# One transformer layer on one core: waits at the seams of attention split by token half and bank, three late activation blocks of Down spread over 18 units, and the first two units reordered

**Profiler page.** The page is one execution under the profiler, slowest core; times in us unless marked ns, Lnnn a source line. Parts: engine busy times, 40 slices in busy tenths (PEclk is TensorE's granted clock), DMA queues, the critical chain, the costliest instruction groups (busy, mean ns, idle before and its releaser), DMA issues.

```text
span 2405.5 us, 28712 instructions
## 1 busy us (share of the span) xinstructions
PE 2393.3 (99%) x10921; PEld 1983.5 (82%) x10921; DVE 1838.9 (76%) x2233; ACT 1390.4 (58%) x1680; POOL 0.4 (0%) x5
## 2 busy tenths in 40 slices
PE   9999999999999999999999999999999999999999
PEld 7888888878888877888888888888888888788887
DVE  6889899797986666657656788558888987896855
ACT  6666666664555665454455555356666666655553
POOL 0000000000000000000000000000000000000000
PEclk9999999999999999999999999999999999999999
DMA  7776767656656654666634666567676767565664
GB/s 244 208 232 193 236 201 224 203 176 212 202 182 193 183 155 135 193 183 183 192 115 131 201 195 198 190 182 209 199 224 205 216 214 219 171 213 193 206 194 165
DMA packets 231284, 467.05 MB, mean 194 GB/s; under 512 B 52649, under 2 KB 54641, under 8 KB 231153
## 3 DMA queue, kind: packets, MB, share of 16 engines
q1 hardware_dynamic: 230704, 464.96, 63.2%
q10 hardware_dynamic: 448, 0.34, 0.0%
HBM read 453.70 MB, written 2.10 MB: 189 GB/s over the span
## 4 chain that ended last, share of the span: by engine, by line
PE 96%; DVE 3%; ACT 0%; issue 0%; DMA 0%; SPq 0%; ACTq 0%
PE ps L467 38%; PE ps L487 12%; PE ps L489 12%; PE ps L488 12%; PE ps L589 6%; PE ps L591 6%; PE ps L590 6%; PE ps L663 1%; PE ps L679 1%; DVE wl L1390 1%; PE ps L505 1%; PE ps L690 1%; PE ps L813 0%; DVE TL_d L1501 0%; PE ps L497 0%
## 5 line engine op out<-in xcount | busy, mean ns | idle before, releaser
L1390 DVE TENSOR_TENSOR wl<-raw,wh 128x1024 fp32r<-128x1024 f32 x773 | 934.3, 1221 | 462.8 <-ACT wh L953 458.1
L953 ACT ACTIVATE wh<-raw 128x1024 fp32r<-128x1024 f32 x773 | 810.2, 1056 | 688.2 <-PE ps L467 387.3
L487 PE MATMUL ps<-wh,hT 128*128 128x512 f32 x1160 | 453.9, 391 | 2.0 <-DVE hT L1410 1.3
L489 PE MATMUL ps<-wh,hT 128*128 128x512 f32 x1160 | 451.5, 389 | 0.0
L488 PE MATMUL ps<-wl,hT 128*128 128x512 f32 x1160 | 451.4, 389 | 0.0
L467 PE MATMUL ps<-wh,hT 128*128 128x512 f32 (+1 forms) x1536 | 415.0, 388 | 1.2 <-DVE om L1659 1.0
L467 PEld LDWEIGHTS ps<-wh,hT 128*128 128x128 f32 x1536 | 283.5, 188 | 57.5 <-issue 1.2
L487 PEld LDWEIGHTS ps<-wh,hT 128*128 128x128 f32 x1160 | 217.8, 188 | 47.1 <-DVE hT L1410 1.6
L489 PEld LDWEIGHTS ps<-wh,hT 128*128 128x128 f32 x1160 | 217.8, 188 | 45.6
L488 PEld LDWEIGHTS ps<-wl,hT 128*128 128x128 f32 x1160 | 217.9, 188 | 44.4
L467 PE MATMUL ps<-wl,hT 128*128 128x512 f32 (+1 forms) x768 | 234.6, 387 | 0.0
(11 more groups left out here) (318 smaller groups left out, 3099.5 us busy)
## 6 DMA issues: line engine op xcount, KB each, us to landing
raw<-in_w_in SPq DMA_DIRECT2D x208, 512.0 KB, 3.7
raw<-in_w_gate SPq DMA_DIRECT2D x176, 512.0 KB, 4.0
raw<-in_w_up SPq DMA_DIRECT2D x176, 512.0 KB, 4.6
raw<-in_w_down SPq DMA_DIRECT2D x176, 512.0 KB, 4.5
raw<-in_w_o SPq DMA_DIRECT2D x32, 512.0 KB, 4.4
raw<-in_w_ple_gate SPq DMA_DIRECT2D x32, 512.0 KB, 4.4
raw<-in_w_br_mla SPq DMA_DIRECT2D x16, 512.0 KB, 4.0
raw<-in_w_br_dil SPq DMA_DIRECT2D x16, 512.0 KB, 4.2
```

The source lines that it names most:

```text
L487: pe.matmul(ps[:, b0 + t, :], xh, wh[:, s, c], start=first, stop=False)
L489: mm = pe.matmul(ps[:, b0 + t, :], xl, wh[:, s, c], start=False, stop=last)
L953: act.activation(wh[:, j % SLOTS, :], raw[:, j % SLOTS, :], ACT.Copy).then_inc(hi_ready, 1)
L1390: dve.tensor_tensor(wl[:, j % SLOTS, :], raw[:, j % SLOTS, :], wh[:, j % SLOTS, :].bitcast(F32), ALU.subtract).then_inc(lo_ready, 1)
```

**Starting point.**

| | before |
|---|---|
| time, median of 3 runs | 2408.36 us (2407.91 to 2410.57) |
| profiled execution, its own time | 2407.3 us |
| its span in the trace | 2405.5 us |
| TensorE matmul busy | 2393.3 us (99%), 10921 matmuls |
| VectorE busy | 1838.9 us (76%) |
| ScalarE busy | 1390.4 us (58%) |
| granted TensorE clock, mean | 0.999 |
| DMA | 467.05 MB, mean 194 GB/s |
| chain that ended last | TensorE 96%, VectorE 3% |

**Computes.**

```python
x = x + 0.5 * swiglu(rmsnorm(x, g_ffn1), w1_gate, w1_up, w1_down)      # (silu(h@wg) * (h@wu)) @ wd, D_FF = 5632
h = rmsnorm(x, g_mix)
proj = h @ w_in
# A: latent attention, 8 heads, causal; q and kv from low-rank latents, QK-norm, rotary
cq = rmsnorm(proj[..., OFF_CQ:OFF_CKV], g_cq);  q = cq @ w_uq
ckv = rmsnorm(proj[..., OFF_CKV:OFF_KR], g_ckv); kv = ckv @ w_ukv
o_mla = causal_block_attention(q, k, v)
# B: three dilated window groups, 8 heads of 128 each, merged by their softmax denominators
for g, (win, dil) in enumerate(DIL_GROUPS):
    o, m, l = dilated_window_attention(qg, kg, vg, dil, win // dil)
gates = sigmoid(proj[..., OFF_GATE:])
merged = gates[0] * (o_mla @ w_br_mla) + gates[1] * (o_dil @ w_br_dil)
x = x + merged @ w_o
x = x + 0.5 * swiglu(rmsnorm(x, g_ffn2), w2_gate, w2_up, w2_down)
x = x + sigmoid(rmsnorm(x, g_ple) @ w_ple_gate) * (p @ w_ple_proj)
```

**Patch.** There are four parts. In the head, ScalarE and VectorE no longer split unit 0 before the first activations, and ScalarE copies unit 0 in two halves with a semaphore for the first one; TensorE runs the first two units in another order (`first_unit`): the products that need only `wh` first, then the transposes that stood ahead of the units, then those with `wl`. In Down, the three activation blocks that are left over from gate and up (forms, high parts and low parts) are placed at other unit numbers, up to 18 instead of 10. The V tiles are written in four pieces, one for each token half and bank, ScalarE taking the first bank and VectorE the second of each half, with the order of the halves turned round for the last group. The wait for the last low part of the first attention's output moves from before the key projection of the dilated groups to behind the first token half of its first unit, and the V tile waits are split by half in the same way.

```diff
@@ -201,7 +201,7 @@
 
         raw_in = [sem(f"raw_in{j}") for j in range(SLOTS)]
         hi_ready, lo_ready = sem("hi_ready"), sem("lo_ready")
-        unit_done = sem("unit_done")
+        unit_done, first_hi = sem("unit_done"), sem("first_hi")
         x_first, x_in = sem("x_first"), [sem(f"x_in{j}") for j in range(4)]
         ident_in, row1_in, rows_in, consts_in, gains_in, p_in = (
             sem(n) for n in ("ident_in", "row1_in", "rows_in", "consts_in", "gains_in", "p_in"))
@@ -222,9 +222,9 @@
         mla_sq, mla_var, mla_dev, mla_inv, mla_scaled, q_rotated, mla_ready, mla_turned, rT_q, rT_k, nT_even, nT_odd = (
             sem(n) for n in ("mla_sq", "mla_var", "mla_dev", "mla_inv", "mla_scaled", "q_rotated", "mla_ready",
                              "mla_turned", "rT_q", "rT_k", "nT_even", "nT_odd"))
-        dil_tok, dil_sq, dil_ss, dil_var, dil_dev, dil_ready, dil_turned, dil_T, dil_v = (
+        dil_tok, dil_sq, dil_ss, dil_var, dil_dev, dil_ready, dil_turned, dil_T, v_left, v_right = (
             sem(n) for n in ("dil_tok", "dil_sq", "dil_ss", "dil_var", "dil_dev", "dil_ready", "dil_turned",
-                             "dil_T", "dil_v"))
+                             "dil_T", "v_left", "v_right"))
         score_done, masked, exp_done, prob_ready, prob_turned, pT_ready, pv_done, o_hi, o_lo = (
             sem(n) for n in ("score_done", "masked", "exp_done", "prob_ready", "prob_turned", "pT_ready",
                              "pv_done", "o_hi", "o_lo"))
@@ -290,6 +290,7 @@
             return [(r // 2 * len(DOWN_PAIRS) + q, q, p) for q, p in enumerate(DOWN_PAIRS) if p // 2 == c]
 
         CHUNK_HIGHS = (4, 5, 6, 8, 9, 10, 12, 13)
+        LATE_FORMS, LATE_HIGHS, LATE_RESTS = (0, 6, 14), (2, 8, 16), (5, 10, 18)
 
         def left_blocks(K, k):
 
@@ -467,10 +468,12 @@
                         mm = pe.matmul(ps[:, b0 + 2 * t + m, 0:e - c], a, w[:, s, c:e], start=first, stop=last)
                 return mm
 
-            def wide_unit(n, j, k, hi, lo, b0, width, K):
+            def wide_unit(n, j, k, hi, lo, b0, width, K, second=None):
 
                 pe.wait_ge(lo_ready, n + 1)
                 for t in range(T):
+                    if t and second:
+                        second()
                     mm = wide_tile(j, t, k, hi, lo, b0, width, K)
                 mm.then_inc(unit_done, 1)
 
@@ -489,6 +492,29 @@
                         mm = pe.matmul(ps[:, b0 + t, :], xl, wh[:, s, c], start=False, stop=last)
                 mm.then_inc(unit_done, 1)
 
+            def first_unit(j):
+
+                for kk in range(2):
+                    if j == 0 and kk == 0:
+                        pe.wait_ge(first_hi, 1)
+                    else:
+                        pe.wait_ge(hi_ready, j + 1)
+                    k = 2 * j + kk
+                    for t in range(T):
+                        for a in (hTh, hTl):
+                            pe.matmul(ps[:, t, :], a[:, k, t * P:(t + 1) * P], wh[:, j, kk * BANK:(kk + 1) * BANK],
+                                      start=(k == 0 and a is hTh), stop=False)
+                    if j == kk:
+                        pe.wait_ge(x_in[j], 16)
+                        turn(res, (LEFT[1:2], LEFT[2:4])[j], 5 + j)
+                pe.wait_ge(lo_ready, j + 1)
+                for kk in range(2):
+                    k = 2 * j + kk
+                    for t in range(T):
+                        mm = pe.matmul(ps[:, t, :], hTh[:, k, t * P:(t + 1) * P], wl[:, j, kk * BANK:(kk + 1) * BANK],
+                                       start=False, stop=False)
+                mm.then_inc(unit_done, 1)
+
             def turn_blocks(src, b0, done):
 
                 for c in range(BANK // P):
@@ -524,16 +550,16 @@
             def gate_up(u0, f):
                 r = 2 * f
                 for j in range(KD // 2):
-                    if f == 0 and j == 1:
-                        pe.wait_ge(x_in[1], 16)
-                        turn(res, LEFT[2:4], 6)
                     entry(r, j)
                     pe.wait_ge(tr_lo, 2 * PAIRS[r] + 2 * j + 2)
                     if f == 0 and j == KD // 2 - 1:
                         pe.wait_ge(rows_in, 16 * 7)
                         n = 3 * KD + NG + 2
                         pe.transpose(ps[:, 7, 0:n], grow_rest[:, :], ident[0:n, 0:n]).then_inc(gains_turned, 1)
-                    square_unit(u0 + j, j, 2 * j, hTh, hTl, 0, KD)
+                    if f == 0 and j < 2:
+                        first_unit(j)
+                    else:
+                        square_unit(u0 + j, j, 2 * j, hTh, hTl, 0, KD)
                 pe.wait_ge(gcol_ready, 2)
                 for j in range(KD // 2):
                     square_unit(u0 + KD // 2 + j, j, 2 * j, hTh, hTl, 4, KD)
@@ -706,9 +732,6 @@
             pe.transpose(ps[:, 2, 0:KD], grow_1[:, :], ident[0:KD, 0:KD]).then_inc(gains_turned, 1)
             for _ in range(WARM // 2):
                 pe.matmul(ps[:, 3, 0:P], ones[:, :], ones[:, :], start=True, stop=True)
-            pe.wait_ge(x_in[0], 16)
-            turn(res, LEFT[1:2], 5)
-
 
             gate_up(U_GU1, 0)
             pe.wait_ge(sig_ready, T * FFN_TURNS)
@@ -730,7 +753,8 @@
             pe.wait_ge(tr_lo, 2 * C_PAIRS + NG)
             for h in range(2):
                 if h:
-                    pe.wait_ge(dil_v, 2)
+                    pe.wait_ge(v_left, 2)
+                    pe.wait_ge(v_right, 2)
                 for k in range(LQ // P):
                     wide_unit(U_UQ + h * (LQ // P) + k, k, k, cTh, cTl, 4 * h, HQ, LQ // P)
             ch, cl = cTh[:, LQ // P:NG, :], cTl[:, LQ // P:NG, :]
@@ -793,8 +817,9 @@
 
             def first_q(u):
                 if u == 0:
-                    pe.wait_ge(dil_v, 4)
-                wide_unit(U_QK + u, u, u, hTh, hTl, 0, UNIT, KD)
+                    pe.wait_ge(v_left, 4)
+                wide_unit(U_QK + u, u, u, hTh, hTl, 0, UNIT, KD,
+                          (lambda: pe.wait_ge(v_right, 4)) if u == 0 else None)
 
             assert len(items) == KD
             attention(0, mla_scores, mla_values, 1, prob_m, pT_m, 4, 5, 6, first_q)
@@ -812,9 +837,11 @@
                                 c0 = (4 - 4 * a) * BANK + h * S + t * P
                                 mm = pe.transpose(flat[:, c0:c0 + P], tok[:, t, h * HD:(h + 1) * HD], ident[:, :])
                         mm.then_inc(dil_turned, 1)
-                    wide_unit(u0 + k, k, k, hTh, hTl, 4 * a, UNIT, KD)
-
-            pe.wait_ge(o_lo, len(items))
+                    wide_unit(u0 + k, k, k, hTh, hTl, 4 * a, UNIT, KD,
+                              (lambda: pe.wait_ge(o_lo, len(items))) if a and k == 0 else None)
+
+            pe.wait_ge(masked, len(items))
+            pe.wait_ge(pT_ready, len(items))
             with pe.Fori(0, GROUPS - 1) as g:
                 pe.wait_ge(dil_T, PRIMED + 4 * g)
                 qk_pass(2 * g + 1, 1, U_QK + KD + g * (2 * KD))
@@ -842,10 +869,12 @@
             def first_gates(u):
 
                 if u == 0:
-                    pe.wait_ge(dil_v, 6)
+                    pe.wait_ge(v_right, 6)
                 if u == KD // 2:
                     pe.wait_ge(gate_out, 1)
                 square_unit(U_MERGE + u, u, 2 * (u % (KD // 2)), hTh, hTl, 2, KD)
+                if u == 0:
+                    pe.wait_ge(v_left, 6)
 
             attention(len(items), dil_scores, dil_values, GROUPS, prob_d, pT_d, 4, 6, 0, first_gates)
 
@@ -1084,8 +1113,8 @@
             def last_a(f, k):
                 if k == 2:
                     turned_out(f, FFN_TURNS - 1, 6)
-                if k % 4 == 1 and k < 12:
-                    chunk_high(f, EARLY_CHUNKS + k // 4)
+                if k in LATE_HIGHS:
+                    chunk_high(f, EARLY_CHUNKS + LATE_HIGHS.index(k))
 
             def turned_high(n, i, ready, dst, done):
                 act.wait_ge(ready, n + 1)
@@ -1117,7 +1146,9 @@
 
             def v_tile(g, b0):
                 act.wait_ge(unit_done, (U_V0, U_V1, U_V2)[g] + KD)
-                act.activation(vd[:, g, 0:UNIT], banks(b0, UNIT), ACT.Copy, scale=inv[:, 0:1]).then_inc(dil_v, 1)
+                for t, done in ((1, v_right), (0, v_left)) if g == GROUPS - 1 else ((0, v_left), (1, v_right)):
+                    act.activation(vd[:, g, t * UNIT:t * UNIT + BANK], ps[:, b0 + 2 * t, :], ACT.Copy,
+                                   scale=inv[:, t:t + 1]).then_inc(done, 1)
 
             def square_heads(t, src, step, width):
 
@@ -1165,7 +1196,6 @@
                 between(len(items) - 1)
 
 
-            split(0, 0)
             act.wait_ge(gains_turned, 1)
             act.activation(gcol[:, 0:KD], ps[:, 2, 0:KD], ACT.Copy).then_inc(gcol_ready, 1)
             act.wait_ge(gcol_ready, 1)
@@ -1173,6 +1203,10 @@
                 high(hTh, 0, PAIRS[0], LEFT[n:n + 1], 4 + n)
                 if n:
                     split(n, n)
+                else:
+                    act.wait_ge(raw_in[0], 16)
```

(19 more changed lines are left out.)

**Effect.** Change in run time: -0.31%.

| | before | after |
|---|---|---|
| time, median | 2407.93 us (2406.80 to 2410.92, 8 runs) | 2400.86 us (2399.90 to 2401.58, 8 runs) |
| ratio, after to before | | 0.9969, 95% interval 0.9959 to 0.9979 |
| profiled execution, its own time | 2407.3 us | 2401.54 us |
| its span | 2405.5 us | 2399.7 us |
| TensorE matmul busy | 2393.3 us (99%) | 2390.7 us (100%) |

The change makes the kernel 7.1 us or 0.31% faster (interval 0.21 to 0.41%), more than the 0.2% that the forecast's chances go by and more than the 3.7 us forecast.

The account below looks back on a forecast made before the run. TensorE was taken to bound the kernel, busy 2393.3 of 2405.5 us. Waits of 5.0 us won less 1.3 us lost at the head gave 3.7 us, so 2404.7 us, range 2402.3 to 2407.3 in 8 cases of 10.

Parts of the forecast that it names:

- the forecast's chances: Whole kernel: 0.35 for faster by over 0.2%, 0.61 for within 0.2%, 0.04 for slower.
- The mechanism: Two Downs: VectorE prepares three late blocks ahead of the second fast pair; spread over 18 units, all 3.4 us go.
- the size of the waits: TensorE's waits that the change aims at, taken as listed: 5.0 us in all.
- the seams of attention: Key projection: 1.0 us hides behind the first token half; V tile: 0.6 us goes, two engines evicting each half.
- the forecast's sum: Whole kernel: 5.0 us of waits won less 1.3 us lost at the head, 3.7 us faster.
- the chain: Head: transposes near 13.1 us, then 3.8 us through ScalarE and VectorE, so the third unit starts near 17.0, not 15.63.
- A loss of 1.3 us: Head: the third unit's later start costs an estimated 1.3 us that nothing gives back, as TensorE has no slack.

**Why the prediction was wrong.**

**The main cause of the gain: waits in the two Downs.** Before, VectorE made the forms of the last activation block, eight instructions from 507.80 to 509.91 us, right ahead of the low part of weights that TensorE's second seven-product pair needed. TensorE stood still for 1.45 us in the first Down and 1.44 us in the second. With the placement of the late blocks changed alone, the kernel took 2403.57 us for 2408.93, 5.4 of the 7 us. With only that last block moved it took 2403.17 us beside 2408.20, 5.0 us faster, and both waits were gone; but by matmul starts 1.1 us was lost again in each Down, as two later pairs were held up, so spreading the other two blocks is part of the gain. The mechanism was forecast rightly, also that with all three spread no later pair would be held up.

**The step that failed: the size of the waits.** The forecast took 3.4 us for the two Downs and 1.6 us for the seams of attention (where the V tiles are now written in pieces and the waits stand later), the times that the view of waits lists. Measured alone, they gave 5.4 and 2.3 us (the seams: 2406.66 for 2408.93). The intervals of these times are wide (3.1 to 8.2 and 0.2 to 4.6 us); what shows that the listed waits were too small are the starts of the matmuls. The view counts idle time from the modelled end of the last matmul, 0.39 us after its start, while the next one normally starts after 0.23 us; and the start behind the one that ended a wait comes after 0.34 us. Counted from starts, the waits listed as 1.62 us in the first Down cost 2.15, and a pause listed as 0.17 us at the third pair cost 0.65, since a hold-up just ahead of it was too short to be listed. Set side by side, the starts give 2.9 us in the first Down and 2.2 in the second, 5.1 us for the 3.4 listed, and 2.2 us net for the seams. Of these, 0.5 us came at the first query unit, whose wait is listed as 0.2 and was left out of the forecast's sum.

**What was left out of the sum: the clock behind a wait.** In the profile of before the granted clock read 0.57 in the stretch from 2102 to 2106 us, right behind the wait that ended at 2100.68; seven starts in a row came 0.43 us apart for 0.23, at 1.2 GHz in place of 2.4, and with the slower ones at both ends this cost 1.6 us. The same wait in the first Down was not followed by one in that profile, but was in the one of the kernel with only the new head. The Trainium skill states, in "TensorE: Matmul & The Clock Gate", Part 1, that the clock has just these two levels and that the half-rate one is the default, which activity releases. The trace agrees on the two levels. The page's start-to-start figures for 512 columns, 426.7 ns at the lower level and 215.7 at the upper, stand against 0.43 and 0.23 us here; for the upper one the measured 0.23 decides.

**The head: the chain was right, its price is not settled.** The forecast was that the third unit would start at 17.0 us in place of 15.63, because the transposes for it had moved behind eight matmuls of the second unit. It started at 16.80, after a wait of 1.87 us; issuing those transposes four matmuls sooner cut the wait to 0.95 us and the time to 2399.02 us (beside 2408.20 for before). A loss of 1.3 us against the old head is neither shown nor excluded by the times: the change without its new head took 2400.63 us beside 2408.93 for before, with it 2400.86 beside 2407.93, and the new head alone 2409.63 beside 2408.93 (ratio 1.0004, interval 0.9995 to 1.0013). The 1.3 us came from comparing with one execution of before, whose first unit ran at full clock and whose first weights came early. Four profiles of kernels that keep the old head had its first unit at 1.2 GHz, wholly or in part, and started the fourth unit at 21.81, 22.37, 22.76 and 23.19 us, where the profile of before had 20.14; the two with the new head had 22.90 and 23.03, and the one with the transposes sooner 20.24. The clock is not all of it: the old head makes its first activations only after the copy of the first unit of weights, which began at 5.75 us in the profile of before and at 5.91, 5.86, 6.27 and 6.81 us in those four. So up to 1.1 us of their delay came with the weights, which the new head doesn't wait for there. That the old head's losses at its start about equal what the new head loses behind its wait fits these profiles, but isn't shown.

**The sum.** Parts alone: -5.4, -2.3 and +0.7 us, together -7.0, against -7.07 us measured, though the head's +0.7 is inside the noise and each of the three has an interval of 2 us or more to either side. Forecast were -3.4, -1.6 and +1.3. Both size errors point one way, so the time fell under the range's lower end of 2402.3 us.

What stays open is when the low clock follows a wait. The eight profiles have eight waits of 1.44 to 1.87 us behind the first unit; behind four of them a stretch at the lower level began 1.5 to 1.7 us after the wait's end, behind the other four none did. The mean granted clock of each run points the same way: in the kernels that keep the waits in the Downs (before, the new head alone, the seams alone) it is below 1.000 in 39 of 60 runs, in the five kernels without them in 8 of 36. The clock is not the whole spread, though. The times of the whole change fall into two groups, 2399.90 to 2400.42 and 2401.31 to 2401.58 us, some 1.3 us apart. The profiled execution, which has the low stretch behind its 1.9 us wait and a mean of 0.999, belongs to the upper one, but two of that group's four runs have a mean of 1.000. What set those two apart isn't known.

**What to carry to other kernels.**

Price a wait on a saturated TensorE by the start of the matmul behind it less the start of the one before it, less the usual distance, and add what the next ones take to get back to pace; a list of idle times is a lower bound: 3.4 us listed for 5.1 in the Downs here, 1.8 for 2.2 at the seams. Where several small jobs stand in a helper engine's stream, look at what stands directly ahead of the operation that ended the wait: moving that one block took away both long waits. Then look at the starts of the matmuls behind it, as something later may now be held up: here 2.2 us were lost again until the other blocks were spread too. Don't price a start-up from one profile: five profiles of one and the same head spread over 3 us, more than the change to it was about.

**What the runs showed of the hardware that was not expected.**

- Behind four of eight waits of 1.4 to 1.9 us the clock fell to 1.2 GHz, 1.5 to 1.7 us after the wait's end (behind 2100.68 us before, behind 16.80 us after), at 1.4 to 1.6 us each. Between the start-up and the last 2 us it fell nowhere else in the eight profiles.
- The same instructions at the head ran their first unit at either level: matmul starts 0.23 us apart in one profile and 0.43 in four others, and in three of these the clock column of the profile still read 1.00.
